# Step inputs loaded from POOL's queue, two stages for m3, and three sets of work at other steps

**Profile.** How to read it: one execution, slowest core, us unless ns; L and a number is a source line. 1 busy time by engine, 2 the same in 40 slices (tenths; PEclk the granted TensorE clock), 3 DMA queues, 4 the chain that set the end, 5 groups by cost and what they waited for, 6 DMA issues and landing times.

```text
span 770.3 us, 9455 instructions; the slowest of 8 cores (751.3 to 770.3 us)
## 1 busy us (share of the span) xinstructions
PE 718.8 (93%) x3560; PEld 584.1 (76%) x3560; DVE 537.5 (70%) x470; ACT 401.8 (52%) x474; POOL 419.1 (54%) x402
## 2 busy tenths in 40 slices
PE   8999999999999996998959799999899996899995
PEld 5888888888888885887848688888768664777773
DVE  4436983898666545485794469998658645789985
ACT  4555723443345425333464535554558755667774
POOL 5888999999999683005990099999000100012100
PEclk9999999999999998999989899999969999999999
DMA  8898735588497769554555536697948899899993
GB/s 255 262 312 290 256 97 155 187 260 259 162 299 246 255 191 315 186 205 164 171 171 183 185 120 235 235 267 252 312 161 275 254 338 335 262 321 335 325 346 145
DMA packets 68267, 184.56 MB, mean 240 GB/s; under 512 B 23408, under 2 KB 23664, under 8 KB 67968
## 3 DMA queue, kind: packets, MB, share of 16 engines
q1 hardware_dynamic: 44496, 155.33, 61.5%
q10 hardware_dynamic: 20672, 17.57, 7.5%
q0 software_dynamic: 3056, 11.08, 4.5%
HBM read 169.54 MB, written 14.42 MB: 239 GB/s over the span
## 4 chain that ended last, share of the span: by engine, by line
PE 43%; POOL 30%; DMA 13%; issue 8%; DVE 2%; ACT 1%; SPq 1%; DVEq 0%; POOLq 0%; ACTq 0%
PE psum L1596 13%; PE psum L1597 12%; PE psum L1598 12%; DMA raw<-in_wstream 8%; POOL win_tmp L797 7%; POOL m_stage L797 6%; POOL window L797 6%; POOL small L646 3%; POOL small L651 2%; DMA cc_q<-in_c_ir 2%; DMA m3d<-m_stage 2%; PE psum L1825 2%; ACT heads L972 1%; POOL turner L822 1%; POOL bb_q L651 1%
## 5 line engine op out<-in xcount | busy, mean ns | idle before, releaser
L1274 DVE TENSOR_TENSOR rests<-raw,heads 128x1024 fp32r<-128x1024 f32 x248 | 369.2, 1515 | 188.6 <-ACT heads L972 186.9
L972 ACT ACTIVATE heads<-raw 128x1024 fp32r<-128x1024 f32 x248 | 259.5, 1054 | 259.8 <-PE psum L1598 149.3
L1598 PE MATMUL psum<-rests,x_hi 128*128 128x512 f32 x360 | 140.7, 391 | 0.0
L1596 PE MATMUL psum<-heads,x_hi 128*128 128x512 f32 x334 | 133.5, 400 | 1.6 <-DVE rests L1274 0.9
L1597 PE MATMUL psum<-heads,x_lo 128*128 128x512 f32 x334 | 131.1, 392 | 0.0
L1597 PE MATMUL psum<-x_hi,rests 128*128 128x512 f32 x256 | 99.7, 389 | 0.0
L1596 PE MATMUL psum<-x_hi,heads 128*128 128x512 f32 x248 | 98.3, 396 | 0.0
L1598 PE MATMUL psum<-x_lo,heads 128*128 128x512 f32 x248 | 96.6, 390 | 0.0
L1598 PEld LDWEIGHTS psum<-rests,x_hi 128*128 128x128 f32 x360 | 68.1, 189 | 14.7
L1596 PEld LDWEIGHTS psum<-heads,x_hi 128*128 128x128 f32 x334 | 63.1, 189 | 17.4 <-issue 4.1
L1597 PEld LDWEIGHTS psum<-heads,x_lo 128*128 128x128 f32 x334 | 63.3, 190 | 11.1
(11 more groups left out here) (242 smaller groups left out, 1284.2 us busy)
## 6 DMA issues: line engine op xcount, KB each, us to landing
raw<-in_wstream SPq DMA_DIRECT2D x240, 512.0 KB, 6.6
raw<-in_xT SPq DMA_DIRECT2D x16, 512.0 KB, 5.9
row_parts<-in_rows_in ACTq DMA_DIRECT2D x16, 512.0 KB, 7.1
raw<-in_xrow SPq DMA_DIRECT2D x12, 512.0 KB, 4.9
turned<-u_stage ACTq DMA_DIRECT2D x16, 256.0 KB, 5.3
m2d<-m_stage ACTq DMA_DIRECT2D x8, 512.0 KB, 3.6
m3d<-m_stage POOLq DMA_DIRECT2D x8, 512.0 KB, 4.9
u_ring<-turned SPq DMA_DIRECT2D x8, 512.0 KB, 6.3
```

Source lines behind the costliest of these rows:

```text
L972: done = A.activation(dst[:, 0:tiles, :], src[:, 0:tiles, :], ACT.Copy)
L1274: done = V.tensor_tensor(dst[:, 0:tiles, :], src[:, 0:tiles, :], hi[:, 0:tiles, :], ALU.subtract)
L1596: T.matmul(bank, a_hi, b_hi, start=first, stop=False)
L1598: return T.matmul(bank, a_hi, b_lo, start=False, stop=last)
```

**Starting point.**

- time, median of three runs: 773.85 us (772.41 to 787.4)
- profiled execution, time: 772.29 us
- its span, slowest core: 770.3 us (cores 751.3 to 770.3)
- TensorE busy: 718.8 us (93%)
- VectorE busy: 537.5 us (70%)
- ScalarE busy: 401.8 us (52%)
- POOL busy: 419.1 us (54%)
- DMA: 184.56 MB, mean 240 GB/s
- step input products start: 286.1, 301.6, 320.6, 346.9, 364.7, 388.6, 408.6, 432.2 us

**Task.**

```python
def reference(x, norm_pre, w_in, ...):
    h = rms_norm(x, norm_pre[l])
    proj = h @ w_in[l]
    u_s, z_s, q, k, v, z_r, gl_s, gl_r = jnp.split(proj, SPLIT_IDX, axis=-1)
    y_s = s5_mixer(u_s, ...) * jax.nn.silu(z_s)       # diagonal state space scan, GELU, half-GLU
    y_r = retention(q, k, v) * jax.nn.silu(z_r)       # chunkwise, 8 heads
    m = (jax.nn.sigmoid(gl_s) * (y_s @ w_proj_s5[l])
         + jax.nn.sigmoid(gl_r) * (y_r @ w_proj_ret[l]))
    x = x + rms_norm(m @ w_out[l], norm_post[l])
```

**Modification.** The function that loads step inputs moves from SyncE's program to POOL's: parts 0 and 1 are issued after the last part of m3, 2 to 4 after the scan factors, 5 to 7 inside the first half of the scan. m3 is built in two stages in turn, and a part waits for the store two parts back. Of the "m" steps that carry a step input, the 7th and the 11th become the 6th and the 10th (counted from 0), for parts 5 and 7. The transposes of g to rows come two steps earlier. VectorE's first k block of the second half waits for all stores of m3, whose second stage lies over its buffers.

```diff
--- before.py
+++ after.py
@@ -220,7 +220,7 @@
 DIAGONALS_AT = {window_at(n): half for half, n in enumerate((12, 20))}
 SPREAD_AT = {window_at(n): half for half, n in enumerate((14, 21))}
 TURN_AT = {window_at(n): j for j, n in enumerate((20, 22, 26, 29, 31, 34, 36, 38))}
-STEP_IN_AT = {t: j for j, t in enumerate([window_at(n) for n in (43, 44, 46)] + [nth("m", n) for n in (2, 5, 7, 9, 11)])}
+STEP_IN_AT = {t: j for j, t in enumerate([window_at(n) for n in (43, 44, 46)] + [nth("m", n) for n in (2, 5, 6, 9, 10)])}
 K_AT = {**{window_at(n): (b,) for b, n in enumerate((10, 11, 12, 13))}, T_M - 1: (4, 5), T_M: (6, 7)}
 X_OWN_AT = {window_at(42): range(2, 4), window_at(43): range(4, 6), window_at(44): range(6, 8)}
 SIGNS_AT = window_at(13)
@@ -236,7 +236,7 @@
 Y_FIRST = T_OWN + 26
 Y_AT = {Y_FIRST + n: n for n in range(Y_STEPS)}
 GATES_AT = Y_FIRST + 6
-G_TO_ROWS_AT = T_GLU - 2
+G_TO_ROWS_AT = T_GLU - 4
 G_TURN_AT = T_GLU + 2
 YS_TURN_AT = {T_WS - 7: 0, T_WS - 2: 1}
 M_TURN_AT = {T_WS + 8: 0, T_WS + 12: 1, T_OUT + 1: 2, T_OUT + 5: 3}
@@ -327,7 +327,7 @@
         k_rot = at("k_rot", MT + 32768, [P, QK])
         k_zeta = at("k_zeta", MT + 34816, [P, 2, QK])
         m2_stage = at("m2_stage", MT + 28672, [P, 8 * P])
-        m3_stage = at("m3_stage", MT + 43008, [P, 8, STEP, GROUP])
+        m3_stages = [at(f"m3_stage{n}", MT + at_, [P, 8, STEP, GROUP]) for n, at_ in enumerate((43008, 32768))]
         ones_sb = at("ones_sb", MT + 47104, [P, P])
         rz = at("rz", MT + 47616, [P, PAST, HEADS])
         eye_raw = at("eye_raw", MT + 47872, [P, WIDE])
@@ -551,23 +551,6 @@
                 sp.dma_start(raw[:, raw_slot(e), 0:tiles, :], src.rearrange("p (k n) -> p k n", k=2)[:, 0:tiles, :]
                              ).then_inc(raw_loaded[raw_slot(e)], 16)
 
-            def load_step_inputs(j):
-                n = j % 2
-                if j == 0:
-                    sp.wait_ge(u_stored, 12 * 16)
-                    sp.wait_ge(m3_ready, 16)
-                if j == 1:
-
-                    sp.wait_ge(m3_stored, 8 * 16)
-                if j == 4:
-                    sp.wait_ge(u_stored, 16 * 16)
-                if j >= 2:
-                    sp.wait_ge(step_in_full, j - 1)
-                    sp.wait_ge(u_own_taken, j - 1)
-                sp.wait_ge(m2_stored, 16 * (j + 1))
-                sp.dma_start(u_ring[n][:, :, :], turned[j].rearrange("(p g c) -> p g c", p=P, g=8)).then_inc(u_loaded[n], 16)
-                sp.dma_start(m2_ring[n][:, :], m2d[j]).then_inc(m2_loaded[n], 16)
-
             def load_decays():
 
                 sp.wait_ge(q_rotated, 1)
@@ -604,18 +587,11 @@
             constants_after = 15
             decays_after, tables_after = first_after(T_OWN - 3), first_after(T_OWN)
             residual_after, gates_after = first_after(after_own("gs", 3)), first_after(GATES_AT + 1)
-            after_entry = {}
-            for j in STEP_IN_AT.values():
-
-                before = next(at for at, i in STEP_IN_AT.items() if i == j - 2) + 2 if j >= 2 else window_at(41) + j
-                after_entry.setdefault(first_after(before + 1) - 1, []).append(j)
             for e in range(len(ENTRIES)):
                 load(e)
                 if e == 1:
                     for dst, src in ((step_sb, log_step), (lam_r, lam_re), (lam_i, lam_im)):
                         sp.dma_start(dst, src).then_inc(rates_loaded, 16)
-                for j in after_entry.get(e, ()):
-                    load_step_inputs(j)
                 if e == constants_after:
                     load_constants()
                 if e == decays_after:
@@ -829,14 +805,34 @@
                 def pows(a):
                     return a[:, 1:9, gs].rearrange("p t g -> p g t").unsqueeze(3).broadcast_to([P, 8, STEP, GROUP])
 
-                stage = m3_stage[:, :, :, :]
-                if j:
-                    pool.wait_ge(m3_stored, 16 * j)
+                stage = m3_stages[j % 2][:, :, :, :]
+                if j >= 2:
+                    pool.wait_ge(m3_stored, 16 * (j - 1))
                 by_halves(stage, coefs(cc_p, gs), pows(pow_re), ALU.mult)
                 by_halves(win_tmp, coefs(cc_q, gs), pows(pow_im), ALU.mult)
                 by_halves(stage, stage, win_tmp, ALU.subtract, m3_ready)
                 pool.wait_ge(m3_ready, 2 * (j + 1))
-                pool.dma_start(m3d[j], m3_stage[:, :, :, :].rearrange("p g t h -> p (g t h)")).then_inc(m3_stored, 16)
+                if j:
+                    pool.wait_ge(m3_stored, 16 * j)
+                pool.dma_start(m3d[j], stage.rearrange("p g t h -> p (g t h)")).then_inc(m3_stored, 16)
+
+            def load_step_inputs(j):
+                n = j % 2
+                if j == 0:
+
+                    pool.wait_ge(m2_full, 8)
+                    pool.wait_ge(u_stored, 12 * 16)
+                if j == 1:
+
+                    pool.wait_ge(m3_stored, 7 * 16)
+                if j == 4:
+                    pool.wait_ge(u_stored, 16 * 16)
+                if j >= 2:
+                    pool.wait_ge(step_in_full, j - 1)
+                    pool.wait_ge(u_own_taken, j - 1)
+                pool.wait_ge(m2_stored, 16 * (j + 1))
+                pool.dma_start(u_ring[n][:, :, :], turned[j].rearrange("(p g c) -> p g c", p=P, g=8)).then_inc(u_loaded[n], 16)
+                pool.dma_start(m2_ring[n][:, :], m2d[j]).then_inc(m2_loaded[n], 16)
 
             def advance(src, dst, level, n, groups=slice(0, 32), done=None):
 
@@ -874,8 +870,13 @@
                         pool.wait_ge(u_own_taken, 8)
                         pool.wait_ge(step_in_full, 8)
 
+                    if half == 0:
+                        load_step_inputs(5)
                     for level in range(3):
                         for first in range(0, CHUNKS >> level + 1, 16):
+                            if half == 0 and (level, first) in ((0, 32), (1, 0)):
+
+                                load_step_inputs(6 + level)
                             carry(level, (first << level + 1) + (1 << level) - 1, 1 << level, 16, slice(16 * half, 16 * half + 16),
                                   first_tree_done if half == 0 and level == 2 else None)
 
@@ -911,7 +912,11 @@
                 window_turner(j)
                 m3_part(j - 1)
             m3_part(7)
+            for j in range(2):
+                load_step_inputs(j)
             scan_factors()
+            for j in range(2, 5):
+                load_step_inputs(j)
             pool.wait_ge(m3_stored, 8 * 16)
             scan()
 
@@ -1324,6 +1329,7 @@
 
                     dve.wait_ge(u_stored, 16 * 16)
                     dve.wait_ge(m2_stored, 8 * 16)
+                    dve.wait_ge(m3_stored, 8 * 16)
                 rotate(psum[:, bank, :].rearrange("p (g d) -> p g d", d=HALF_QK), k_cos, k_sin, k_rot[:, :], b, k_rotated)
                 dve.wait_ge(k_rotated, b + 1)
                 if b < PAST:
```

**Predicted.** TensorE, busy 93% of the span, was taken as the bound, with idle time to win. Terms 6.7 + 3 + 12 + 2.5 + 1, about 25 us, less 4 us returning: 21 us off 773.85 us, so 753 us, range 745 to 764 us.

**Effect.** Change in run time: -1.2%.

The changed kernel takes 0.9879 of the time before, with a 95% interval of 0.9851 to 0.9907: about 9.4 us less than the 775.73 us median of the executions measured beside it. The forecast was 21 us less. Executions that ran 1.5% above the fastest, or in which one die lagged at a lower clock, are left out of every ratio.

What follows compares the result with a forecast made beforehand.

Steps and rivals of the forecast that it cites:

- the gap near 295 us: Ahead of the second step input product: TensorE's 6.7 us wait for state copies goes, with near 3 us of slow clock.
- the 4 us that come back: Inputs of neighbouring m steps lie only about 11 us apart, so up to 2 us may return twice as waits.
- The waits in front of new m jobs: Three waits, 13.5 us, where a new m job needs the states' banks; issuing one m step sooner removes about 12 us.
- The clock term: Slow clock over the 105 us stretch with the m job waits, mean 0.93: 2 to 3 us go, counted as 2.5.
- The transposes of g, forecast at 1 us: Two steps earlier they remove the 2.7 us wait for g_lo; counted as 1 us since the DMA engines are full there.
- The fear of a slower kernel: POOL, waiting for ring buffers, holds the scan; loads for the later five products come late, some 2 us each; near 780 us.

Runs made afterwards that it cites:

- the first comparison: The changed kernel, whole, against the kernel before, 20 executions: median 770.18 us against 775.73 us, ratio 0.9879.

**Why the prediction was wrong.**

The direction was right, the size wrong: 21 us less were forecast (753 us), 9.4 us less were measured, and about 11 to 13 us where the clock was not held at 0.81 (three executions with a mean of 761.3 us and a median of 763.5 us beside a median before of 774.26 us on one chip, three with a mean of 763.0 us beside 775.73 us in the first comparison; few executions, so this figure is rough). The main cause of the measured gain is the step input products of parts 5 and 7 standing one m step sooner: that line alone brought 8.5 us (0.9891), the loads and stages alone 2.9 us (0.9963).

Set against the forecast, the larger miss is in the first of its terms: 9.7 us were counted for the gap near 295 us, and the change made for it brought 2.9 us. For the m steps 10.5 us were counted (12 and 2.5, less the 4 us that come back), and their line alone brought 8.5 us.

**The gap near 295 us, forecast at 6.7 us plus 3 us of slow clock: this term was mis-sized, and the most.** The mechanism was right. With SyncE no longer held for the last store of m3, idle time from 285 to 345 us fell to 1.0 us on the slowest core when the loads moved alone, and the clock stayed at 1.00. But they brought 2.9 us, not 9.7 us. The 6.7 us had been read from the slowest core, where the gap was longest. On cores 0 to 7 of that same execution it was 5.1, 2.0, 3.5, 5.6, 1.5, 4.2, none and 6.7 us, 3.6 us in the mean. The slow clock behind it was not on every core either: the mean clock from 285 to 345 us was 0.94 on cores 0, 3 and 7, 0.97 on cores 2 and 5, and 1.00 on the three with the shortest gaps, which comes to 1.8 us in the mean by an estimate from these clocks. Which core is slowest changes from execution to execution, so a wait that varies among cores is worth nearer its mean. That is argued from these rows; no run varied the gap by itself, and why 2.9 us (1.3 to 4.4 us by the interval) and not the full mean reached the end stays open.

**The waits in front of new m jobs, forecast at 12 us plus 2.5 us of clock, with up to 2 us coming back at each of two places: here a wait was missed.** Those waits went, 13.5 us on the slowest core. The forecast looked only for states of the previous part as what a product waits for. It missed that part 6's product, at the second step of m job 2, writes the banks that m job 1 has just left. It waits until VectorE has copied job 1's sums, and VectorE does that behind its splits of weight tiles. Before, TensorE stood still 8.2 us ahead of job 2 and so came to this product after the copies: the wait was hidden. After, it stood open, 4.0 us in front of the product (5.6 us on other cores). It could be read beforehand: the 2.5 us in front of part 4's product in the kernel before, which the forecast didn't use, are the same wait one job earlier. In the whole change 2.6 us more stood ahead of job 1's last step for a weight tile that VectorE split late; with the m steps alone it wasn't there, and its cause is open. On the slowest core idle time from 345 to 450 us fell from 15.2 to 9.6 us in the whole change and to 8.0 us with the m steps alone, by 5.6 and 7.2 us, where 8 us (12 less 4) were forecast. With parts 6 and 7 moved one step later the 4.0 us went and 4.6 us came back where job 3 begins, for 9.5 us of idle time: the wait belongs to the two sets of banks and moves with the product. The clock term was about right: the mean over this stretch rose from 0.93 to 0.95, some 2 us of 105.

**The transposes of g, forecast at 1 us: not settled.** The 2.7 us wait for g_lo went; 1.3 us in front of the earlier transposes came, as ScalarE's strips were not ready. The m steps alone and the loads alone sum to 11.4 us on one chip, and the whole without a held clock to about 11 to 13 us elsewhere; what is left for g is less than these runs resolve. The transposes were not moved alone.

**What no term of the forecast had: the held clock.** In most executions of the first comparison one or more pairs of cores ran at 0.81 for about 160 us from 572 us on. In the profiled one these cores took 763.0 us and the others 753.0 us in the mean. Of the eleven executions that the ratio uses eight had it: all eleven average 765.8 us, the three without it 763.0 us (765.82, 764.08, 759.15). All sixteen of that comparison's twenty that had it average 769.6 us, 6.6 us more than those three, so the 3 us are the least of what it cost. It isn't made by the change: the kernel before showed it in 2 of 12 executions on another chip, and adding a pause to the changed kernel didn't keep it away (3 of 9). So it accounts for about 3 us of what the first ratio lacks, and for nothing of the distance between 21 us and the 11 to 13 us without it: that distance lies in the two terms above. The fear of a slower kernel, with late loads from POOL's queue, didn't come true: the turned inputs landed in 6.8 us, and on the profiled slowest core no product waited for a load, as the 3.0 and 4.0 us in front of two of them end with VectorE's copies of the sums.

**What to carry to other kernels.**

When work is moved out of a wait, list every wait that the old idle time was covering, not only the one that ended last: here the copies out of other banks had lain in the shadow of an 8.2 us wait, and 4.0 to 5.6 us of it came out. A wait of the same kind that is already open elsewhere in the trace (2.5 us in front of part 4's product) tells where to look. When the metric is the slowest of eight cores and a wait differs among them, read it on all eight before pricing it: here the longest was 6.7 us, the mean 3.6 us, and removing it brought 2.9 us. Run each part of a change alone before crediting one: the single line about m steps held 8.5 us, and the larger rewrite of the loads 2.9 us.

**What the runs showed of the hardware.**

The granted clock has a third level. On pairs of cores (0 and 1, 2 and 3, 4 and 5, 6 and 7) the clock stood at 0.81 of full speed, between 1.2 and 2.4 GHz, with a mean near 0.943 over the span; in the profiled execution this lasted about 160 us, from 572 to 732 us, on cores 0, 1, 4 and 5. TensorE had been busy nearly all of the 450 to 540 us stretch before it, but so it had on the other cores (88.5 to 90.0 of 90 us on all eight), which stayed at full speed outside their short falls to 0.50. The Trainium skill, "TensorE: Matmul & The Clock Gate", Part 1, tells of a limiter of peak current that takes a die to 13/16 of 2.4 GHz, which is 0.8125, once three of its cores run dense matmuls. The level agrees with this case's 0.81.
The lower clock cost less than its ratio. Scaled by the clock alone, 160 us at 0.81 would lose 30 us of full speed (160 x 0.19). But in dense runs a matmul of 512 columns started every 0.262 us at 0.81 and every 0.228 us at full speed, so 160 us lose about 21 us by an estimate from these two. Of that, some 8 us were idle time on the cores at full speed: from 566 to 726 us these stood idle 9.3 us in the mean (8.5 to 10.0 us), the four others 1.7 us (1.0 to 2.8 us). What is left, about 13 us, is near the 10 us in the mean by which the cores with the held clock ended later.
